# A hybrid decoder layer on eight cores: the mixer's core steps placed by one table per engine over eleven projection chunks, score and update banks re-assigned, log decays double-buffered

## The edit

- Every prompt chunk and sample chunk has a slot number. Each core has a base, the slot after its unit's last chunk (one more behind a sample unit), and one table per engine says at which offset from the base each step is issued. TensorE's steps lie at offsets 0 to 8, the other engines' at up to 12, so cores of neighbouring units overlap. Drains of chunk n-1 go ahead of an engine's steps of slot n.
- GpSimd's rotations stand at offsets -6 and -5, gains at -2 and 1, merges at 8 and 12.
- Scores go to bank 4, over the transposed keys that have been copied out; both update halves use bank 5, and the second waits for state step 1 in place of the mask.
- The samples' state updates are waited for in fours (two banks, four sequences); each group takes two pairs of sequences from two groups of 32 token rows, so each state load and store is two DMAs.
- E, its end factors gx and the head gains are double-buffered. The five z chunks of the next head go one each into units R0, G1, R1, G2 and R2 (before: all in G3), the softplus goes to the start of G3, two scans to each of nine slots, and the centring (`midcum`) to slot 3 of R3.

```diff
+Z_IN = {("R", 0): 0, ("G", 1): 1, ("R", 1): 2, ("G", 2): 3, ("R", 2): 4}
...
-    if a == "G" and b == 3 and h < 3:
-        for j in range(5):
-            out.insert(2 + 2 * j if j < 4 else len(out), ("z", h + 1, j))
+    j = Z_IN.get((a, b))
+    if j is not None and h < 3:
+        out.insert(5, ("z", h + 1, j))
...
+SLOT = [c for c in CHUNKS if c[0] not in ("gal", "z")]
+SLOT_OF = {c: n for n, c in enumerate(SLOT)}
+CORES = [u for u in UNITS if u[1] in ("G", "R")]
+SAMPLES = [u for u in UNITS if u[2] == 4]
+
+
+def base(w):
+
+    n = 1 + max(SLOT_OF[c] for c in _chunks_of(w) if c[0] != "z")
+    i = CORES.index(w)
+    return n + (1 if w[2] < 4 and i and CORES[i - 1][2] == 4 else 0)
+
+
+BASE = {w: base(w) for w in CORES}
+LAST_SLOT = len(SLOT) + 14
+
+
+def steps_at(n, tables):
+
+    out = []
+    for w in CORES:
+        o = n - BASE[w]
+        if -8 <= o <= 14:
+            out += [(w, x) for x in tables[w[1] + ("s" if w[2] == 4 else "")].get(o, ())]
+    return out
...
-        m.E = ms([128, NTOK], F32)
+        m.E = [ms([128, NTOK], F32) for _ in range(2)]
...
+    PE_AT = {"G": {0: ("tr",), 1: ("sc",), 2: ("u0",), 4: ("o0",), 5: ("u1",), 8: ("o1",)},
+             "R": {0: ("tr",), 1: ("sc",), 2: ("u0",), 4: ("o0",), 5: ("u1",), 8: ("o1",)},
+             "Gs": {0: ("tr",), 1: ("sc",), 5: ("s0",), 6: ("s1",), 7: ("s2",), 8: ("s3",)},
+             "Rs": {0: ("tr",), 2: ("sc",), 5: ("s0",), 6: ("s1",), 7: ("s2",), 8: ("s3",)}}
+
+    def seq_at(q, x):
+
+        return 8 * (q // 2) + 2 * (q % 2) + 4 * (x // 2) + x % 2
...
                 pe.wait_ge(*d_hT(18))
-                pe.wait_ge(*d_hT(17))
-            elif bk < 6:
-                pe.wait_ge(*state_read(last, bk - 4))
+            elif last[2] == 4:
+                pe.wait_ge(*d_P(last, 15))
             else:
-                pe.wait_ge(*out_read(last, bk - 6))
...
+        def scores():
+            if b == 4:
+                pe.wait_ge(*d_Zk(u))
+                if a == "R":
+                    pe.wait_ge(*d_T(u, "k"))
+                kk = m.s_ke if a == "G" else m.s_kT
+                pe.matmul(out=bank(4)[:, 0:128].rearrange("p (j c) -> p j c", j=NSB), lhsT=kk[:], rhs=zq(), start=True, stop=True).then_inc(*p_S.up(u))
+                return
+            pe.wait_ge(*(d_T(u) if a == "G" else a_qkT(u)))
             for i in range(4):
-                mm = pe.transpose(out=bank16(4)[:, i * 128:(i + 1) * 128], in_=m.ke[:, i * 128:(i + 1) * 128], identity=identb[:])
-            mm.then_inc(*p_T.up(u))
-            free(5)
-            for i in range(4):
-                mm = pe.matmul(out=bank(5)[:, i * 128:(i + 1) * 128], lhsT=m.ke[:, i * 128:(i + 1) * 128], rhs=m.qe[:, i * 128:(i + 1) * 128], start=True, stop=True)
+                kk = m.ke[:, i * 128:(i + 1) * 128] if a == "G" else m.qkT[:, i, 128:256]
...
         def update(hf):
+            if hf:
+                pe.wait_ge(*d_P(u, 1))
+            elif last is not None:
+                pe.wait_ge(*(d_P(last, 15) if last[2] == 4 else d_P(last, 3)))
+            else:
+                pe.wait_ge(*d_hT(18))
             if a == "G":
                 pe.wait_ge(*d_T(u))
-            if hf:
-                pe.wait_ge(*d_AT(u))
             pe.wait_ge(*a_v(u, hf))
             for i in (2 * hf, 2 * hf + 1):
                 kk = m.kT[:, i * 128:(i + 1) * 128] if a == "G" else m.qk[:, i, 128:256]
-                mm = pe.matmul(out=bank(4 + hf)[:, (i % 2) * 256:(i % 2) * 256 + 256], lhsT=kk, rhs=m.v[a][:, i, :], start=True, stop=True)
+                mm = pe.matmul(out=bank(5)[:, (i % 2) * 256:(i % 2) * 256 + 256], lhsT=kk, rhs=m.v[a][:, i, :], start=True, stop=True)
             mm.then_inc(*p_U.up(u, hf))
 
         def out(hf):
-            free(6 + hf)
+            before_ = core_before(u, prompt=hf == 1)
+            if before_ is not None:
+                pe.wait_ge(*out_read(before_, hf))
+            else:
...
-            for j in range(4 * q, 4 * q + 4):
-                mm = pe.matmul(out=po, lhsT=m.Zq[:, j, :], rhs=m.SB[q % 2][:, j % 4, :], start=False, stop=(j == NSB - 1))
+            for x in range(4):
+                mm = pe.matmul(out=po, lhsT=m.Zq[:, seq_at(q, x), :], rhs=m.SB[q % 2][:, x, :], start=False, stop=(q == 3 and x == 3))
             mm.then_inc(*p_o.up(u, q))
-            for j in range(4 * q, 4 * q + 4):
-                bk = 4 + (j // 2) % 2
-                if j % 2 == 0 and j >= 4:
-                    pe.wait_ge(*d_P(u, j - 3))
+            if q:
+                pe.wait_ge(*d_P(u, 4 * q - 1))
+            for x in (0, 2, 1, 3):
+                j = seq_at(q, x)
                 g = 32 * (j // 4)
-                mm = pe.matmul(out=bank(bk)[:, (j % 2) * 256:(j % 2) * 256 + 256], lhsT=m.Zk[g:g + 32, j % 4, :], rhs=m.s_v[g:g + 32, :], start=True, stop=True)
-                if j % 2:
-                    mm.then_inc(*p_U.up(u, j // 2))
-
-        if b == 4:
-            return [turn_s] + [lambda q=q: seqs(q) for q in range(4)]
-        if a == "G":
-            first = [turn_G, lambda: None]
+                mm = pe.matmul(out=bank(4 + x // 2)[:, (x % 2) * 256:(x % 2) * 256 + 256], lhsT=m.Zk[g:g + 32, j % 4, :], rhs=m.s_v[g:g + 32, :], start=True, stop=True)
+            mm.then_inc(*p_U.up(u, q))
...
-        for n, u in enumerate(UNITS):
-            steps = pe_core(pe, UNITS[n - 1]) if n and is_core(UNITS[n - 1]) else []
-            cs = _chunks_of(u)
+        n = 0
+        for u in UNITS:
             if is_core(u):
                 i = load_index(u)
                 pe.wait_ge(*ld_w[i % 3](i))
             else:
-                i = 8 if u[1] == "MK" else 9
-                pe.wait_ge(*ld_w[2](i))
-            done = 0
-            k = 0
-            for c in cs:
+                pe.wait_ge(*ld_w[2](8 if u[1] == "MK" else 9))
+            for c in _chunks_of(u):
                 pe_chunk(pe, c)
-                if c[0] == "z":
-                    continue
-                nc_ = len([x for x in cs if x[0] != "z"])
-                k += 1
-                while done < len(steps) and (k == nc_ or (nc_ == 8 and SLOTS[len(steps)][done] < k) or (nc_ < 8 and done < k * len(steps) / nc_)):
-                    steps[done]()
-                    done += 1
-        for s in pe_core(pe, UNITS[-1]):
-            s()
-
+                if c[0] != "z":
+                    for w, step in steps_at(n, PE_AT):
+                        pe_core(pe, w, step)
+                    n += 1
+        while n <= LAST_SLOT:
+            for w, step in steps_at(n, PE_AT):
+                pe_core(pe, w, step)
+            n += 1
...
+    ACT_AT = {"G": {4: ("c1",), 5: ("c2", "n0"), 7: ("c3",), 8: ("cn",), 9: ("n1",)},
+              "R": {1: ("qkT",), 4: ("c1",), 5: ("c2",), 7: ("c3", "n0"), 8: ("cn",), 11: ("n1",)},
+              "Gs": {0: ("s0",), 1: ("s1",), 6: ("s2",), 7: ("s3",), 9: ("ns",)},
+              "Rs": {0: ("s0",), 1: ("s1",), 6: ("s2",), 7: ("s3",), 11: ("ns",)}}
...
+        for n in range(LAST_SLOT + 1):
+            if 0 < n <= len(SLOT):
+                act_chunk(act, SLOT[n - 1])
+                here = PLACE[SLOT[n - 1]]
+                while zs and PLACE[zs[0]] < here:
+                    expz(act, *zs.pop(0)[1:])
+            for w, step in steps_at(n, ACT_AT):
+                act_core(act, w, step)
+            if n < len(SLOT):
+                act_early(act, n)
+
+    def act_early(act, n):
+
+        c = SLOT[n]
+        if c[0] in ("mk",):
+            return
+        u, k = c[1], SLOT_OF[c] - SLOT_OF[[x for x in _chunks_of(c[1]) if x[0] != "z"][0]]
+        if u[1] == "R" and u[2] in (0, 1, 2) and k == 4:
+            expcum(act, (u[0], "G", u[2] + 1))
+        if u[1:] == ("G", 1) and k == 4:
+            expcum(act, (u[0], "G", 4))
+        if u[1:] == ("G", 3) and k == 0 and u[0] < 3:
+            softplus(act, u[0] + 1)
+        if u[1:] == ("R", 3) and k == 5 and u[0] < 3:
+            decays(act, u[0] + 1)
+            expcum(act, (u[0] + 1, "G", 0))
...
+    DVE_AT = {"G": {1: ("kT",), 2: ("mask",), 3: ("P0",), 4: ("P1",), 6: ("P2",), 7: ("P3", "g0"), 11: ("g1",)},
+              "R": {2: ("mask",), 3: ("P0",), 4: ("P1",), 5: ("t0",), 6: ("P2",), 7: ("P3",), 9: ("t1",)},
+              "Gs": {1: ("turn",), 2: ("mask",), 6: ("s0",), 7: ("s1",), 8: ("s2",), 9: ("s3",), 11: ("gs",)},
+              "Rs": {1: ("turn",), 3: ("mask",), 6: ("s0",), 7: ("s1",), 8: ("s2",), 9: ("s3", "ts")}}
...
-        scans(dve, 0)
-        for n, u in enumerate(UNITS):
-            w = UNITS[n - 1] if n and is_core(UNITS[n - 1]) else None
-            dve_period(dve, u, w)
-        dve_period(dve, None, UNITS[-1])
+        for t in range(17):
+            scan(dve, 0, t)
+        for n in range(LAST_SLOT + 1):
+            if 0 < n <= len(SLOT):
+                dve_chunk(dve, SLOT[n - 1])
+            for w, step in steps_at(n, DVE_AT):
+                dve_core(dve, w, step)
+            if n < len(SLOT):
+                dve_early(dve, n)
+
```

(159 more changed lines are left out.)

423 lines of the change are left out of this document (140 added, 283 removed).

## The program it belongs to

```python
def mixer_block(h, pos, s_gla, s_ret, w_in, w_gla_a2, b_gla_a, g_gla_head, g_ret_head, w_mix_out):
    z = h @ w_in
    (gq, gk, gv, gr, ga_low, rq, rk, rv, rg, gate_a, gate_b) = jnp.split(z, ...)
    log_alpha = jax.nn.log_sigmoid((ga_low @ w_gla_a2 + b_gla_a).astype(jnp.float32)) / GLA_TAU
    o_g, s_gla_new = chunked_decay_linear_attn(gq * GLA_DK ** -0.5, gk, gv, log_alpha, s_gla)
    o_g = rmsnorm(o_g, g_gla_head) * jax.nn.silu(gr)
    rq, rk = rotary(rq, pos), rotary(rk, pos) * RET_DK ** -0.5
    o_r, s_ret_new = chunked_decay_linear_attn(rq, rk, rv, log_gamma, s_ret)
    o_r = groupnorm(o_r, g_ret_head) * jax.nn.silu(rg)
    return (jax.nn.sigmoid(gate_a) * o_g + jax.nn.sigmoid(gate_b) * o_r) @ w_mix_out, s_gla_new, s_ret_new

def step(S, inp):                       # inside chunked_decay_linear_attn, one chunk of tokens
    b = jnp.cumsum(ac, axis=2)
    qe, ke, kd = qc * jnp.exp(b), kc * jnp.exp(-b), kc * jnp.exp(b_last - b)
    scores = jnp.where(mask, einsum('bhtd,bhsd->bhts', qe, ke), 0.0)
    o = einsum('bhts,bhsv->bhtv', scores, vc) + einsum('bhtd,bhdv->bhtv', qe, S)
    return jnp.exp(b_last) * S + einsum('bhsd,bhsv->bhdv', kd, vc), o

def layer(...):
    x = x + rmsnorm(mixer_block(rmsnorm(x, g_pre_mix), ...), g_post_mix)
    x = x + rmsnorm(cross_attn(rmsnorm(x, g_pre_xa), ...), g_post_xa)
    x = x + rmsnorm(square(relu(rmsnorm(x, g_pre_ffn) @ w_up)) @ w_down, g_post_ffn)
```

## The kernel as it stood

| | us |
|---|---|
| median of 3 runs | 2139.63 |
| lowest, highest | 2132.07, 2252.96 |
| the profiled execution, slowest core | 2135.8 (all cores 2114.9 to 2135.8) |
| busy over the span: TensorE, VectorE, GpSimd, ScalarE | 1556.3, 763.8, 678.7, 612.4 |
| the projections' matmuls, L446, 2720 of them | 520.6 busy |

### One profiled run, no edit

One profiled execution on the slowest core, in us unless ns is written; L12 is line 12 of the kernel. 1 busy time (PEld: TensorE's weight loads), 2 busy tenths in 40 slices (PEclk: granted clock), 3 DMA queues, 4 the chain that ended last, 5 costly groups with the idle time before them and its releaser, 6 DMA issues.

```text
span 2135.8 us, 28959 instructions; the slowest of 8 cores (2114.9 to 2135.8 us)
## 1 busy us (share of the span) xinstructions
PE 1556.3 (73%) x8940; PEld 830.0 (39%) x8940; DVE 763.8 (36%) x1480; ACT 612.4 (29%) x1239; POOL 678.7 (32%) x863
## 2 busy tenths in 40 slices
PE   0486876787686876887447668675522999999997
PEld 0244543444353533444223233333421444444444
DVE  1454434544343434434314453543200303131312
ACT  0343342424233332424112232332200303031212
POOL 1233334324232334324343755555213010101011
PEclk9788988788697978889668788887955999999999
DMA  9610235020531235323691032021999920111110
GB/s 178 182 40 33 57 67 110 8 81 12 119 53 35 55 67 113 65 79 72 125 209 40 17 103 84 31 70 40 156 137 167 180 81 26 65 35 60 40 45 31
DMA packets 105772, 169.14 MB, mean 79 GB/s; under 512 B 7636, under 2 KB 59860, under 8 KB 105624
## 3 DMA queue, kind: packets, MB, share of 16 engines
q0 software_dynamic: 36496, 61.94, 19.6%
q1 hardware_dynamic: 69128, 105.36, 15.9%
HBM read 182.54 MB, written 46.66 MB: 107 GB/s over the span
## 4 chain that ended last, share of the span: by engine, by line
PE 52%; issue 11%; DMA 11%; POOL 9%; DVE 8%; ACT 5%; POOLq 1%; SPq 1%; DVEq 0%; ACTq 0%
PE ps L446 16%; PE ps L1876 11%; PE ps L1888 11%; POOL t L1749 3%; PE ps L1369 2%; PE ps L451 2%; DMA t<-cmv 2%; DMA t<-cmk 2%; PE ps L1393 2%; DMA t<-g_rh 2%; POOL t L1095 1%; DMA t<-c_sin 1%; DVE t L872 1%; DMA t<-mscr 1%; DMA t<-xp 1%
## 5 line engine op out<-in xcount | busy, mean ns | idle before, releaser
L446 PE MATMUL ps<-t 128*128 128x256 bf16 (+1 forms) x2720 | 520.6, 352 | 3.1 <-DVE t L892 3.0
L446 PEld LDWEIGHTS ps<-t 128*128 128x128 bf16 x2720 | 285.3, 107 | 197.2 <-issue 78.0
L1093 POOL TENSOR_SCALAR t<-t 128x1 f32<-128x1 f32 (+1 forms) x140 | 30.3, 217 | 743.7 <-ACT t L1909 399.5
L1876 PE MATMUL ps<-t 128*128 128x512 bf16 (+1 forms) x1280 | 238.5, 349 | 22.0 <-DMA t<-hscr 19.7
L1888 PE MATMUL ps<-t 128*128 128x512 bf16 x1088 | 235.6, 379 | 0.0
L1147 POOL TENSOR_TENSOR t<-t 128x512 f32<-128x512 f32 x64 | 81.6, 1274 | 346.6 <-DVE t L926 308.9
L1876 PEld LDWEIGHTS ps<-t 128*128 128x128 bf16 x1280 | 115.0, 98 | 144.9 <-issue 25.2
L1354 PE MATMUL ps<-t 128*128 128x128 bf16 x816 | 68.6, 239 | 124.8 <-POOL t L1757 31.2
L1888 PEld LDWEIGHTS ps<-t 128*128 128x128 bf16 x1088 | 106.4, 98 | 128.1
L1922 DVE SCALAR_TENSOR_TENSOR t<-ps,t 128x512 bf16<-128x512 f32 (+1 forms) x160 | 97.5, 611 | 153.6 <-ACT t L1904 153.6
L786 ACT ACTIVATE t<-ps 128x512 f32<-128x512 f32 x136 | 81.1, 597 | 230.6 <-PE ps L446 224.1
(11 more groups left out here) (159 smaller groups left out, 1985.1 us busy)
## 6 DMA issues: line engine op xcount, KB each, us to landing
t<-xp SPq DMA_DIRECT2D x32, 512.0 KB, 5.7
t<-w_inh POOLq DMA_DIRECT2D x8, 2048.0 KB, 21.4
xscr<-t SPq DMA_DIRECT2D x17, 512.0 KB, 3.5
t<-xscr SPq DMA_DIRECT2D x17, 512.0 KB, 3.7
t<-sgla SPq DMA_DIRECT2D x16, 512.0 KB, 7.7
oglas<-t SPq DMA_DIRECT2D x16, 512.0 KB, 3.9
t<-sret SPq DMA_DIRECT2D x16, 512.0 KB, 7.8
orets<-t SPq DMA_DIRECT2D x16, 512.0 KB, 3.3
```

Of the source, the lines that this page charges most:

```text
L446: mm = pe.matmul(out=bank(b)[:, off:off + w], lhsT=m.hT[:, k, c0 + i * 128:c0 + (i + 1) * 128], rhs=sl[:, k, w0:w0 + w], start=(k == 0), s ...
L1876: mm = pe.matmul(out=bank(f % 4)[:, 0:nt].rearrange("p (i t) -> p i t", i=T), lhsT=w[:, k, (f % 4) * 128:(f % 4) * 128 + 128], rhs=t3.hT[: ...
```

## Expected

The prediction took the mixer's projections to be bound by the order of the engines' lists, not throughput. 120 us of idle plus 60 us of clock make 180 us off 2139.6, so 1960 us, range 1890 to 2060.

## Measured

The kernel now needs 9.8% less time.

The kernel after the change takes 1929.71 us (median; 1928.26 to 1934.23) beside 2140.02 us before: a ratio of 0.9025, 95% interval 0.9001 to 0.9049. The profiled execution has a span of 1927.3 us, its cores between 1910.6 and 1927.3 us.

The account below looks back on a forecast made before the run.

Parts of the forecast that it names:

- TensorE is held up by waits, and no engine by its throughput: Mixer's projections, 926 us: TensorE busy 707 us, VectorE, ScalarE and GpSimd less, so the order of the lists bounds it.
- TensorE's 219 us of idle fall to about 100: Mixer's projections: TensorE's idle of 219 us, mostly waits for steps just issued elsewhere, was to fall to about 100 us.
- less idling gives back about 60 us of clock: Mixer's projections: of 113 us lost to the lower clock level, about 60 us were to come back.
- the rotation moved ahead of the merges: GpSimd: rotation behind the previous unit's merges idles VectorE 8.4 us and TensorE 7.4 us; the table moves it ahead.
- a chunk of slack at every hand-over of a prompt core: Hand-overs between engines in the mixer: the table was to give each about one chunk, 1.9 us, of slack.
- the mask is out of the second update's way by the new banks: TensorE's update waits 58.5 us for VectorE's mask; the change was to take the mask out of its way.
- fours in place of pairs cut the samples' waits: Samples' state updates: 43.8 us of waits in pairs; seven waits of pairs were to become three of fours.
- the samples would stay tied to VectorE: Sample cores: VectorE's four state steps follow a gate drain in each slot, given as a reason about 100 us idle remains.
- the centring at the head's end still stands ahead of GpSimd's steps: Each head's end: GpSimd still has the centring before 1/sqrt steps, given as a reason about 100 us idle remains.
- The sum, 180 us: Mixer's path to the kernel's end: 120 us of idle plus 60 us of clock, 180 us saved, later phases unchanged.

## Review

### Why the prediction's time held and its reason did not

The main cause: the change moved the sample cores and gave room to the prompt cores ahead of them. Before, the core of G1 or G3 had to run inside the three chunks of the sample unit that follows (its four state steps, each a cast on ScalarE and a step on VectorE, 1.3 us apart in the trace), and the samples' quarters came one chunk after another right behind. Now that core goes on at its own pace over the sample unit and beyond, and the samples' quarters start five chunks after their base. With this one part put back in the changed kernel, it took 2124 us instead of 1930 us, 0.991 of the time before; TensorE was idle for 217 us of the stretch again (216 before, 78 after), and nearly all of the added 139 us stood at these cores. Some 50 us of that come from the old places meeting the new banks of scores and updates. By that estimate the part alone is worth about 90 of the 138 us of idle that the change removed, with the clock that goes with them: most of the gain, but not the whole 191 us.

A second pair of kernels bears on it from the other side. With the samples' places and the room for G1 and G3 kept, but the other prompt cores' offsets, the banks, the head's end and the pairs as before, the kernel took 1930 us. With the old places put back in that kernel as well, and the extra slot behind a sample unit taken away, it took 1.005 of the time before. Some 30 of the 127 us of idle that came back there may be the slot's: it puts the first half of two rotations a head ahead of GpSimd's merges. The slot was not tried by itself, and the room for G1 and G3 was not tried apart from the samples' later quarters, so how the gain divides among these is open.

Point by point:

- That TensorE is held up by waits, and no engine by its throughput. Right: after the change VectorE, ScalarE and GpSimd are as busy as before (401, 321 and 324 us of work in the stretch), and it is 210 us shorter. The Trainium skill, page "Perfetto Trace Analysis", section Roofline, calls a kernel latency-bound, by stalls and dependencies, where matmul and HBM utilisation are both low. Here the memory side was low before (64 GB/s, DMA engines busy for 0.29 of the stretch), but TensorE was busy for 0.77 of it, at a mean clock of 0.84, so this case agrees in part only. That waits and not throughput set the time is read from the 216 us of idle.
- That TensorE's 219 us of idle fall to about 100. In size nearly right: 216 to 78 us up to the last chunk. The 100 us were a guess at a total and not a sum of waits, so that they came close is in part luck.
- That less idling gives back about 60 us of clock. Right, 72 us: the same matmuls were busy for 632.7 us instead of 705.2 us, at 0.94 for 0.84. Over all the kernels tried the clock goes with the idle time: 0.94 to 0.96 at 76 to 95 us of idle, 0.92 at 112 us, 0.84 to 0.87 at 193 to 217 us. Among the kernels with the least idle it does not.
- That most of the gain comes from the rotation moved ahead of the merges and from a chunk of slack at every hand-over of a prompt core. This step failed. The rotation was read off the longest single waits of the trace, 7 to 11 us. With the merges moved behind it and nothing else, the kernel before went to 2119 us, with the gains loaded early too to 2114 us: 20 to 30 us. One wait fell from 58.5 to 26.3 us and another rose from 21 to 34 us. Nor does the table move the rotation as the prediction read it: of a unit's two merges the first still stands ahead of the next rotation, and at most units only the second goes behind it. The slack of the other prompt cores shows no gain: with their steps packed at the old offsets (and the other parts undone) the kernel took 1930 us. Slack did count at two cores a head, G1 and G3 in front of the samples, and the prediction did not single them out. With the samples' and these cores' old places put back, GpSimd's order at the other units and all other slack were still there, and the kernel took 2124 us all the same.
- That the mask is out of the second update's way by the new banks. The wait is gone, but not by the banks: with them put back alone the update still had no wait for the mask, the idle rose by 15 us, and the time by an amount that its spread (1943 to 1964 us) leaves open. With the old banks, though, the spread cores cost 43 us more than packed ones (1973 for 1930 us); with them spread, a sample core's transposes wait 29 us for bank 4.
- That fours in place of pairs cut the samples' waits. Wrong as a cause: with pairs put back the kernel took 1937 us, and the pairs' waits were 7.1 us, for 43.8 us before the change. With the fours kept and the old places put back, the waits were 48.0 us. It was their place, not their number.
- That the samples would stay tied to VectorE, and so keep much of the idle time. Wrong, and the same error from the other side: TensorE's three waits at the samples (updates, first output, scores) fell from 85.3 to 16.4 us, half of all the idle that went.
- That the centring at the head's end still stands ahead of GpSimd's steps. It does, by the order of GpSimd's list, but the move of the head's end as a whole nets to nothing: with it put back, the kernel took 1934 us. It saves one wait of 11.6 us at the end of three heads, but the idle falls by 17 us only, and the same matmuls are busy for 17 us more, at a clock of 0.94 for 0.96.

The sum, 180 us for a measured 210 us, came within about 30 us since it was made from the total of the idle time and the clock. These hold whichever part removes the waits, so the nearness of the time says nothing for the reason. The reason was read from the longest waits, and what mattered most were shorter ones at places that recur eight times.

### What to carry to other kernels

Group a stretch's waits by the piece of work they recur in before naming a cause: three families at the samples (43.8, 26.6 and 14.9 us, no wait longer than 6.4 us) outweighed the 58.5 us with the 11 us waits that catch the eye. Where a loop ties one unit's late steps to the next unit's length, look at the shortest unit: here three chunks had to carry what eight carried elsewhere, and letting that core run on by its own count, with the samples' steps later, was worth most of a 10% gain. A wait removed by one reordering often comes back at the next hand-over; put the parts of a change back one at a time, and then in the opposite order, before crediting any of them.

### What was not expected of the hardware

- Four update matmuls of 32 rows and 256 columns take 0.61 us in TensorE's timeline if all four use the same 32 rows, and 0.39 us if they alternate between two groups of 32 rows and between two PSUM banks, both at full clock. All 128 of them were busy for 13.3 us after the change, and for 21.0 us with the neighbouring sequences of the same 32 rows put back (29.1 us before, at a lower mean clock). The rows and the order of the banks were changed together, so which of them gives it is not shown. The trace is in line with the Trainium skill, page "TensorEngine Tiling (Array Packing)", section Key Properties, by which different tiles can load weights and multiply in parallel.
- Idle and clock are not one measure: with the head's end put back TensorE was idle for 17 us more than in the whole change and yet busy for 17 us less (615.7 for 632.7 us), at a clock of 0.96 for 0.94. The kernel with the higher clock is the one with three halts of 11.6 us; what raises its clock was not tried by itself.
